# RMS norm statistics of a decoder trunk: the squares as moving side, 32 columns of weights, and the root turned back

## What was changed

The statistic of 20 norms (the first norm, the eight group norms, the eight head norms and the pre norms of three boundaries) is formed with the mean as weights, 32 equal columns, and the squares as moving side. The four blocks of tokens go to four bands of 32 output partitions. ScalarE takes the root of 128x128 elements. A new step on TensorE, `root_turn`, transposes that tile, and VectorE takes the reciprocal of every 32nd column. The post norms keep their form.

```diff
+QUAD = 32
-        mean_col = sb("mean_col", [P, 3])
+        mean_rows = sb("mean_rows", [P, 3, QUAD])
+        root_rows = sb("root_rows", [P, P])
-        sb("lead_norm", [P, 1168])
+        sb("lead_norm", [P, 952])
...
-        def in_unit(pe, ph, j, rep):
+        def in_unit(pe, ph, j, rep, turn=None):
...
             for c in range(KC):
                 last = product(acc, slot_of(ph, rep), c, hn_hi[:, c, :], hn_lo[:, c, :],
                                c == 0, c == KC - 1)
+                if turn is not None and c == 1:
+                    root_turn(pe, turn)
             last.then_inc(unit_done, 1)
 
         def norm_stat(squares, mean):
 
             for b in range(NB):
-                last = nc.tensor.matmul(b_norm[:, b:b + 1], squares[:, b * P:(b + 1) * P],
-                                        mean_col[:, mean:mean + 1], start=True, stop=True)
+                last = nc.tensor.matmul(b_norm[b * QUAD:(b + 1) * QUAD, 0:P], mean_rows[:, mean, :],
+                                        squares[:, b * P:(b + 1) * P], start=True, stop=True)
             last.then_inc(stat_ready, 1)
 
         def norm_root(act, n):
             act.wait_ge(stat_ready, n + 1)
-            nc.scalar.activation(root[:], b_norm[:, 0:NB], ACT.Sqrt, bias=eps[:]).then_inc(root_ready, 1)
-
-        def norm_turn(dve, n):
-
-            dve.wait_ge(root_ready, n + 1)
+            nc.scalar.activation(root_rows[:], b_norm[:, 0:P], ACT.Sqrt, bias=eps[:]).then_inc(root_ready, 1)
+
+        def root_turn(pe, n):
+
+            pe.wait_ge(root_ready, n + 1)
+            nc.tensor.transpose(b_norm[:, P:2 * P], root_rows[:], ident[:]).then_inc(root_turned, 1)
+
+        def norm_col(dve, name, i=0):
+
+            n = norm_no[name] + i
+            dve.wait_ge(root_turned, turn_no[name] + i + 1)
             if not (isinstance(n, int) and n < 1):
                 dve.wait_ge(rcol_ready, n)
                 dve.wait_ge(bc_ready, n)
-            nc.vector.reciprocal(rcol[:], root[:]).then_inc(rcol_ready, 1)
+            nc.vector.reciprocal(rcol[:], b_norm[:, P:2 * P].rearrange("p (b q) -> p b q", q=QUAD)[:, :, 0]
+                                 ).then_inc(rcol_ready, 1)
...
-            first_unit(pe, 2, (3, lambda: norm_bcast(pe, norm_no["pre0"])))
+            first_unit(pe, 2, {1: lambda: root_turn(pe, norm_no["pre0"]), 3: lambda: norm_bcast(pe, norm_no["pre0"])})
...
                     norm_stat(ssq, 0)
+            root_turn(pe, norm_no[f"pre{b}"])
             norm_bcast(pe, norm_no[f"pre{b}"])
...
             part(4, rest[2:])
+            root_turn(pe, norm_no["group"] + NG - 1)
             begin(5)
...
             norm_stat(yt[:, 0, :], 1)
-            in_unit(pe, MIX, 6 + 6 * g, 6)
+            in_unit(pe, MIX, 6 + 6 * g, 6, norm_no["group"] + g - 1)
             turn_pe(pe, g)
             norm_bcast(pe, norm_no["group"] + g - 1)
...
-                in_unit(pe, QKV, 3 * h + 2, rep + 2)
+                in_unit(pe, QKV, 3 * h + 2, rep + 2, norm_no["head"] + h - 2 if two else None)
...
-            fill([(1, 2), (1, 3), (0, 4), (1, 4)], [(3, 0), (3, 1), (3, 2), (2, 4)])
+            fill([(1, 2)], [(3, 0)])
+            if two and not proj:
+                root_turn(pe, norm_no["head"] + h - 2)
+            fill([(1, 3), (0, 4), (1, 4)], [(3, 1), (3, 2), (2, 4)])
```

More of the change, by code:

```diff
@@ L255, in trunk @@
         part_added, part_added_pool = sem("part_added"), sem("part_added_pool")
-        stat_ready, root_ready, rcol_ready, bc_ready = (
-            sem("stat_ready"), sem("root_ready"), sem("rcol_ready"), sem("bc_ready"))
+        stat_ready, root_ready, root_turned, rcol_ready, bc_ready = (
+            sem("stat_ready"), sem("root_ready"), sem("root_turned"), sem("rcol_ready"), sem("bc_ready"))
         rpre_copied = sem("rpre_copied")
@@ L297, in trunk @@
         order = ["pre0", "group"] + ["post1", "pre1", "post2", "pre2", "head"] + ["post3", "pre3", "post4"]
-        norm_no, n = {}, 0
+        norm_no, turn_no, n, k = {}, {}, 0, 0
         for name in order:
-            norm_no[name] = n
+            norm_no[name], turn_no[name] = n, k
             n += {"group": NG, "head": NH}.get(name, 2 if name.startswith("post") else 1)
+            k += {"group": NG, "head": NH}.get(name, 0 if name.startswith("post") else 1)
         squares0 = {"pre0": 0, **{f"post{b}": KC + (KC - 2) * (b - 1) for b in range(1, 5)}}
@@ L539, in mix_acc, with first_unit @@
             return {2: b_y[:, 0, :], 5: b_y[:, 0, :], 6: b_y[:, 1, :]}.get(j) if j in (2, 5, 6) else acc_of(MIX, j)[:]
-        def first_unit(pe, j, mid=None):
+        def first_unit(pe, j, mid={}):
             pe.wait_ge(lo_made, j + 1)
@@ L548, in first_unit @@
                                halves_of(MIX, j, True))
-                if mid is not None and c == mid[0]:
-                    mid[1]()
+                if c in mid:
+                    mid[c]()
             last.then_inc(unit_done, 1)
@@ L579, in part_stat @@
             for k in blocks(t):
-                nc.tensor.matmul(part_norm(t)[:, k:k + 1], ssq[:, k * P:(k + 1) * P], mean_col[:, 0:1],
+                nc.tensor.matmul(part_norm(t)[:, k:k + 1], ssq[:, k * P:(k + 1) * P], mean_rows[:, 0, 0:1],
                                  start=k == blocks(t)[0], stop=False)
@@ L583, in part_stat @@
             for k in blocks(t):
-                last = nc.tensor.matmul(part_norm(t)[:, k:k + 1], sq[:, 1, k * P:(k + 1) * P], mean_col[:, 0:1],
+                last = nc.tensor.matmul(part_norm(t)[:, k:k + 1], sq[:, 1, k * P:(k + 1) * P], mean_rows[:, 0, 0:1],
                                         start=False, stop=k == blocks(t)[-1])
@@ L792, in boundary_dve @@
                 split_lo_dve(dve, nxt, 2)
-                norm_turn(dve, norm_no["pre0"])
+                norm_col(dve, "pre0")
                 split_lo_dve(dve, nxt, 3)
@@ L834, in boundary_dve @@
             split_lo_dve(dve, nxt, 4)
-            norm_turn(dve, norm_no[f"pre{b}"])
+            norm_col(dve, f"pre{b}")
             dve.wait_ge(rpre_copied, b + 1)
@@ L1119, in first_mix_pe @@
             first_unit(pe, 3)
-            first_unit(pe, 4, (5, steps_back))
-            first_unit(pe, 5, (4, sums_back))
+            first_unit(pe, 4, {5: steps_back})
+            first_unit(pe, 5, {4: sums_back})
             first_unit(pe, 6)
@@ L1125, in first_mix_pe @@
                              start=True, stop=True).then_inc(tot_ready, 1)
-            first_unit(pe, 7, (4, lambda: turn_pe(pe, 0, True)))
+            first_unit(pe, 7, {4: lambda: turn_pe(pe, 0, True)})
         def mix_pe(pe, g, begun=False):
@@ L1390, in mix_dve @@
                 ahead(split_lo_dve, dve, MIX, 7 + 6 * g, 7)
-                norm_turn(dve, norm_no["group"] + g - 1)
+                norm_col(dve, "group", g - 1)
             dve.wait_ge(unit_done, 6 * g + 6)
@@ L1780, in att_dve @@
             if two:
-                norm_turn(dve, norm_no["head"] + h - 2)
+                norm_col(dve, "head", h - 2)
             if one:
@@ L1900, in _ @@
             for i, width in enumerate((D, DI // NG, 2 * DH)):
-                const(nc.gpsimd.memset(mean_col[:, i:i + 1], 1.0 / width))
+                const(nc.gpsimd.memset(mean_rows[:, i, :], 1.0 / width))
             for h in range(NH):
@@ L1997, in _ @@
             split_lo_dve(dve, SOUT, 5)
-            norm_turn(dve, norm_no["group"] + NG - 1)
+            norm_col(dve, "group", NG - 1)
             split_lo_dve(dve, SOUT, 6)
```

## The computation

```python
def rmsnorm(x, g):
    xf = x.astype(jnp.float32)
    y = xf * lax.rsqrt(jnp.mean(xf * xf, axis=-1, keepdims=True) + RMS_EPS)
    return (y * g.astype(jnp.float32)).astype(x.dtype)

# in the Mamba-2 mixer, over 8 groups of 256 channels
    yg = yg * lax.rsqrt(jnp.mean(yg * yg, axis=-1, keepdims=True) + RMS_EPS)
# in attention, over the 128 channels of each of 8 heads
    out = rmsnorm(out, subln_g) * (1.0 - lambda_init)
# around both mixers and both MLPs
        x = x + rmsnorm(m, norm_mix_post[i])
        hn = rmsnorm(x, norm_ffn_pre[i])
```

## The kernel as it stood

| | before |
|---|---|
| median of 3 runs | 1431.72 us |
| the profiled execution's own time | 1431.24 us |
| its span | 1429.5 us |
| TensorE busy (matmul) | 1414.7 us, 99% |
| TensorE weight loads | 1192.2 us, 83% |
| VectorE busy | 1003.6 us, 70% |
| ScalarE busy | 621.3 us, 43% |
| statistic matmuls of the 20 norms (L487) | 160, 250 ns median each |
| roots of the 20 norms (L493) | 20, 264 ns median each |
| mean granted TensorE clock | 0.997 |

### Profiler output for the unedited kernel

The page is one execution under the profiler, slowest core; times in us unless marked ns, Lnnn a source line. Parts: engine busy times, 40 slices in busy tenths (PEclk is TensorE's granted clock), DMA queues, the critical chain, the costliest instruction groups (busy, mean ns, idle before and its releaser), DMA issues.

```text
span 1429.5 us, 21671 instructions
## 1 busy us (share of the span) xinstructions
PE 1414.7 (99%) x7506; PEld 1192.2 (83%) x7506; DVE 1003.6 (70%) x1510; ACT 621.3 (43%) x1019; POOL 112.3 (8%) x85
## 2 busy tenths in 40 slices
PE   8999999999999999999999999999999999999997
PEld 7888888888889888888888977777798888888887
DVE  6988888889337888888623676767488888886123
ACT  6666555557334323323323446556563232323221
POOL 0000000000110000000011032322110000000111
PEclk9999999999999999999999999999999999999998
DMA  4443333432231232323333112121212233233331
GB/s 172 177 139 133 132 124 111 137 142 74 89 133 42 92 103 88 103 92 110 101 101 140 31 61 73 59 74 55 88 65 89 92 100 97 94 105 104 101 101 60
DMA packets 37445, 142.34 MB, mean 100 GB/s; under 512 B 4176, under 2 KB 6352, under 8 KB 35344
## 3 DMA queue, kind: packets, MB, share of 16 engines
q1 hardware_dynamic: 37392, 141.63, 29.1%
HBM read 139.38 MB, written 2.23 MB: 99 GB/s over the span
## 4 chain that ended last, share of the span: by engine, by line
PE 96%; DVE 3%; ACT 0%; issue 0%; DMA 0%; POOL 0%; POOLq 0%; ACTq 0%
PE bank L466 21%; PE bank L468 20%; PE bank L467 20%; PE b_x L466 7%; PE b_x L467 7%; PE b_x L468 7%; PE b_norm L1624 1%; PE b_norm L487 1%; PE b_y L1057 1%; PE b_y L466 1%; PE b_y L468 1%; PE b_y L467 1%; PE b_cb L1584 1%; DVE hn_lo L800 1%; PE b_x L1069 1%; PE b_y L1574 1%
## 5 line engine op out<-in xcount | busy, mean ns | idle before, releaser
L414 ACT ACTIVATE w_hi<-raw 128x1024 fp32r<-128x1024 f32 (+1 forms) x201 | 222.9, 1109 | 405.2 <-PE bank L468 290.9
L429 DVE TENSOR_TENSOR w_lo<-raw,w_hi 128x1024 fp32r<-128x1024 f32 (+1 forms) x181 | 234.1, 1293 | 230.4 <-ACT w_hi L414 230.3
L466 PE MATMUL bank<-hn_hi,w_hi 128*128 128x512 f32 x848 | 337.1, 397 | 0.9 <-DVE hn_lo L781 0.7
L468 PE MATMUL bank<-hn_hi,w_lo 128*128 128x512 f32 x848 | 331.3, 391 | 0.0
L467 PE MATMUL bank<-hn_lo,w_hi 128*128 128x512 f32 x848 | 330.8, 390 | 0.0
L466 PEld LDWEIGHTS bank<-hn_hi,w_hi 128*128 128x128 f32 x848 | 159.6, 188 | 35.8 <-issue 2.0
L468 PEld LDWEIGHTS bank<-hn_hi,w_lo 128*128 128x128 f32 x848 | 159.6, 188 | 34.1
L467 PEld LDWEIGHTS bank<-hn_lo,w_hi 128*128 128x128 f32 x848 | 159.8, 188 | 31.8
L466 PE MATMUL bank<-h_hi,w_hi 128*128 128x512 f32 (+1 forms) x352 | 127.9, 363 | 0.0
L468 PE MATMUL bank<-h_hi,w_lo 128*128 128x512 f32 (+1 forms) x352 | 127.6, 362 | 0.0
L467 PE MATMUL bank<-h_lo,w_hi 128*128 128x512 f32 (+1 forms) x352 | 127.6, 362 | 0.0
(11 more groups left out here) (316 smaller groups left out, 2439.4 us busy)
## 6 DMA issues: line engine op xcount, KB each, us to landing
raw<-w_up SPq DMA_DIRECT2D x80, 512.0 KB, 3.3
raw<-w_mix SPq DMA_DIRECT2D x48, 512.0 KB, 3.3
raw<-w_dn SPq DMA_DIRECT2D x32, 704.0 KB, 4.1
raw<-w_qkv SPq DMA_DIRECT2D x20, 512.0 KB, 3.3
acs_bc<-scratch SPq DMA_DIRECT2D x8, 1024.0 KB, 5.6
ecs_bc<-scratch SPq DMA_DIRECT2D x8, 1024.0 KB, 4.6
raw<-w_sout SPq DMA_DIRECT2D x16, 512.0 KB, 3.2
first_raw<-w_up SPq DMA_DIRECT2D x8, 512.0 KB, 6.4
```

The source lines that it names most:

```text
L414: nc.scalar.activation(halves_of(ph, j if own else rep, own or first and j < 4)[0], raw_of(ph, rep, first and j < 4), ACT.Copy).then_inc(h ...
L429: nc.vector.tensor_tensor(lo, raw_of(ph, rep, first), hi.bitcast(F32), ALU.subtract).then_inc(lo_made, 1)
L466: nc.tensor.matmul(acc[:], wh, hi, start=first, stop=False)
L468: return nc.tensor.matmul(acc[:], wl, hi, start=False, stop=last)
```

## Expected

The prediction took TensorE, busy 99% of the span, to bound the kernel. It summed 1431.7 + 22 (mixer) + 2 (first norm, boundaries) - 2.5 (attention) = 1453 us, range 1446 to 1458, slower 0.93.

## Measured

Slower: a run takes 2.0% more time than it did.

| | before | after |
|---|---|---|
| median of 5 runs | 1430.97 us | 1460.33 us |
| lowest to highest | 1430.45 to 1433.48 us | 1458.01 to 1462.22 us |
| ratio, 95% interval | | 1.020 (1.0189 to 1.0211) |
| the profiled execution's own time | 1431.24 us | 1462.22 us |
| its span | 1429.5 us | 1460.4 us |

The account below looks back on a forecast made before the run.

Parts of the forecast that it names:

- The wait at the turn, with the turn itself: Mixer: TensorE stands from about 171.6 to 174.4 us for ScalarE's root, then turns; about +3.1 us in each group.
- VectorE would not catch up: Mixer: VectorE stays tied to TensorE, root late in every group; the opposite way, catching up, would give about 1427 us.
- The statistic: Four statistic matmuls on TensorE, 0.81 us before; with 32 columns of weights perhaps half, 0.4 us a norm saved.
- The turn: One more step on TensorE in each of 20 norms, about 0.2 us added with its entry and exit.
- Attention: ScalarE takes the root 0.30 us behind the statistic, before the turn, so the change gains 1 to 3 us in all.
- The first norm and the three boundaries: Norms outside mixer groups and attention heads: a loss of about 0.5 us each, +2 us together.
- the mixer's sum: Seven groups, each with about 3.1 us of waiting and turning on TensorE: 7 x 3.1 = +22 us.
- the 1453 of the sum: Whole kernel: 1431.7 + 22 (mixer) + 2 (first norm, boundaries) - 2.5 (attention) = 1453 us.

## Looking back

### Why the prediction was wrong

The main cause of the outcome is that TensorE, which sets the time, was made to wait inside a unit of the mixer for a root that ScalarE makes about 3 us later, in each of seven groups. With the turn alone put five chunks later the kernel took 1429.66 us instead of 1460.33; with the wait alone put into the kernel before it took 1457.12 us. In the mixer the seven waits cost 23.0 us and the lower clock behind four of them 8.2 us; the new form itself takes 2.2 us off there.

- The wait at the turn, with the turn itself, was forecast at 3.1 us, seven times, 22 us. The wait alone measured 2.92 to 3.12 us in the seven groups. With the waits filled by matmuls that nobody needs, the mixer (from its first group statistic to its last) took 305.1 us, and with the turn put five chunks later 282.1; the difference, 23.0 us, is what the seven waits cost. Right.
- That VectorE would not catch up was right: the wait was 2.98 us in one group and 2.98 us in the next, and VectorE stood 3.35 us for TensorE's unit behind it instead of 0.45.
- The statistic was forecast to save 0.4 us a norm, about half. Measured from product to product around it the statistic cost 0.90 us before (169.07 to 170.43 us less two products of 0.23) and 0.55 after (177.78 to 178.79 us), so it saved 0.35: nearly right. The Trainium skill (TensorEngine Tiling (Array Packing), section Key Properties) says that different tiles of the array can load weights and multiply at the same time. The trace agrees: the eight passes of the four matmuls, 128 columns each, start within 0.15 us in two lots of four, the four of a lot within 0.02 us, while four transposes of 128 columns held TensorE for 0.36 us (95.70 to 96.06 us before).
- The turn was put at about 0.2 us and costs 0.11: in attention the products around it lie 0.57 us apart instead of 0.46. Attention gained 2.9 us where 1 to 3 were forecast.
- The first norm and the three boundaries were put at 0.5 us each, +2 us. From the statistic to the first product behind the spread the first norm took 4.02 us before and 4.85 after, with a wait of 0.94 us at its turn, and a boundary 1.95 and 2.13: 0.8 and three times 0.2 us, 1.4 in all. The stretches outside mixer and attention grew by 1.3, 1.3 and 2.2 us, 4.8 in all. The difference lies mostly in three waits of TensorE for VectorE's low halves of the weights (1.12, 0.47 and 1.03 us) that the kernel before does not have; the two later ones were absent with the turn put later and with the waits filled. What brought them was not tried.
- **The step that failed** is the mixer's sum: the prediction multiplied the wait by seven and put what comes behind it at nothing, as if the products ran on at full speed. TensorE had never stood still for long in the mixer before, and its clock was 1.00 there. After four of the seven waits the granted clock was 0.50, the level of 1.2 GHz, and a product took 0.43 us instead of 0.23 for 3 to 6 us. From one group's statistic to the next it was 41.10 us before, 44.07 with a wait and the full clock behind it, and 46.84 with a wait of the same 2.98 us and such a stretch behind it. All four stretches together cost 8.2 us, shown by filling the waits with matmuls that nobody needs: the clock stayed at 1.00, the mixer took 305.1 us instead of 313.3, and the kernel took 1452.26 us instead of 1460.33, close to the 1453 of the sum without that term; with it the sum would have been about 1461 us.

The Trainium skill (TensorE: Matmul & The Clock Gate, section What's actually happening) says that a gate lets through half of the pulses or all of them, depending on how busy TensorE has been. By that rule the filled wait keeps the full clock, and it did. The same section says that the point of the change differs from run to run; here, too, waits of one length ended either way, and the times of the changed kernel go from 1458.01 us at a mean clock of 0.994 to 1462.22 us at 0.991.

### What to carry to other kernels

Before a new step on the engine that sets the time is put into a stream, look up in the trace when its input is made, not when the work that leads to it was started: here the statistic was early and the root 3 us late, since the engine between them works through other things first. A wait of TensorE costs more than its length where the clock falls behind it, so price it with both terms. The same step five chunks later turned a loss of 2.0% into a gain of 0.16% (1429.66 us; ratio 0.9984, interval 0.9974 to 0.9994).

### What the runs showed of the hardware

In the changed kernel the granted clock fell to 0.50 at four of seven waits of TensorE, 2.92 to 2.99 us long, and stayed at 1.00 at the other three, of which one was the longest, 3.12 us. In the kernel before with the wait alone it fell at four of seven as well, at waits of 2.75, 2.67, 2.52 and 2.53 us, and not at three of 2.52 to 2.53 us. There the fall could come after the wait: the products ran at 0.23 us from 93.70 to 94.63 us, and at 0.43 us from 94.94 us on. Why one wait brings the lower clock and another of the same length does not is not shown here. With 24 matmuls of 256 columns in each wait the clock stayed at 1.00 at all seven. Four float32 matmuls on four bands of 32 output partitions, with 128 columns each, held TensorE for 0.36 us.
